# Four value tiles per visit instead of two, in the attention stage of a hybrid decoder layer

## The chip, the cores and the metric

The kernel runs on one core of a Trainium2 chip. The metric is the device time of one execution in microseconds, as the median over runs of the same program.

## The reference, cut to what matters

One decoder layer on 512 tokens of width 1024. One input projection feeds three parallel groups of heads: native sparse attention (NSA), dilated window attention and a gated linear recurrence. Their outputs are concatenated and go through one output projection, then a squared-ReLU MLP and a gated embedding. The change touches the NSA heads:

```python
p_c, _ = _softmax_masked(s_c, cmp_end[None, :] <= t[:, None])        # compressed keys
o_c = jnp.einsum('bkgqn,bknd->bkgqd', p_c.astype(dt), v_cmp)
...
o_s = jnp.einsum('bkgqjl,bkqjld->bkgqd', p_s.reshape(shp).astype(dt), v_sel)   # selected blocks
...
o_w = jnp.einsum('bkgqn,bknd->bkgqd', p_w.astype(dt), vwi)            # window
o = gi[..., 0:1] * o_c + gi[..., 1:2] * o_s + gi[..., 2:3] * o_w
```

With 512 tokens every one of the eight key blocks is selected, so the selected branch and the window branch are both causal attention over all keys, with different keys and values. There are two key/value heads with three query heads each.

## The kernel before, in words

Every engine has its own program, written out by hand, and they meet at semaphores; nothing reorders the work. TensorE's program is the one that the diff changes. The stage in question is the step `nsa` (times below from 138 to 256 us).

**Units.** The work is cut into 24 NSA units: query head `g` of its group (0 to 2), branch `b` (0 selected, 1 window), query tile `i` of 128 rows in the order 3, 0, 2, 1. Each unit holds both key/value heads `k`. Four more units, 24 to 27, are the dilated heads' query tiles. Four units with one `g` and `b` are a group; there are six, 0 to 5. A unit goes through:

- `scores(u)` (L2039) on TensorE, into one of two pairs of PSUM banks; it waits until the rows of the unit two before are out of them. For units 24 and up this is L2055 and L2064.
- VectorE (L1584; L1556 to L1564 for the dilated units) adds the distance penalty and finds the row's maximum; ScalarE takes the exponential (L986); VectorE divides by the sum (L1539, L1540).
- `transposes(u)` (L2180): up to four 128x128 tiles for each head, into bank 4 for head 0 and bank 5 for head 1. Head by head it waits for L1540 and until the last unit's transposes are out of that bank (L2176).
- ScalarE copies the transposed weights to SBUF (`t_copy`, L941).

**Value products.** `values(grp, s)` (L2192) multiplies key tile `s` of a group's transposed weights with the values of that tile and adds it up in bank 6 (`OB`), for the queries from tile `s` on: 512, 384, 256 or 128 columns. Both heads run side by side, on 64 columns of the array each. The last tile of a window group adds the compressed branch (L2196). Tile 0 waits until all four units of the group are transposed and copied, and for a selected group until VectorE has read bank 6 (`mix_lo`). Two units after the last tile, ScalarE (L964) and VectorE (L1545) split the finished bank into a high and a low part.

**The order of TensorE's program.** The loop goes over pairs of units (`first`, `first + 1`): scores of both, transposes of `first - 2`, the dense filling of both, transposes of `first - 1`, value products. The filling is other work of the layer, cut in slices: the input projection's last jobs up to unit 19, then eight products of the last stage, one for each unit from 20 to 27 (`product`, L2076). Each filling product is three matmuls of 512 columns (L1840, L1841, L1842). All of them write one bank, 7 (`FB`). The first slice of a new job waits until the last job is out of it (VectorE L1331 for the jobs here), and each `product` waits until the one before is out of it (`y_ev`, ScalarE L960).

Two kinds of pair have another order. In pair (10, 11) the compressed branch's probabilities are transposed (`turn_cmp`, L2163) into banks 4 and 5, then come the value products, and then the transposes of unit 9, which wait until ScalarE has copied banks 4 and 5 out (`ct_ev`, L977). In pairs (20, 21) to (26, 27) the order is: product of `first`, value products, transposes of `first - 1`, product of `first + 1`.

**Who else depends on it.** ScalarE's program at a unit: exponential, `t_copy(u - 2)`, then `product_copy` (L960) or a high split of weights (L778, which VectorE's low split L1219 waits for). VectorE's at a unit: rows of `u`, division of `u - 1`, then L1331 and low splits. Neither is changed.

Of the kernel before, what the change touches and what calls it, by code (L numbers as in the profile page):

```python
# [18 lines left out]
TT = SEQ // P  # L19
# [85 lines left out]
def build(nc, xn, xt, wst, gpre, gvec, gpost, pos, w2, ctab, lmask, eye, out):  # L105
# [3 lines left out]
    with ctx:  # L109
# [408 lines left out]
        NU, N_ROWS = len(units), NKV * len(units)  # L518
# [30 lines left out]
        def pieces(u):  # L549

            if NU + 2 <= u < NA:
                return [(5, 2 * (u - NU - 2)), (5, 2 * (u - NU - 2) + 1)]
            n = u - 6
            return [(n // TT, n % TT)] if 0 <= n < 5 * TT else []

        QB = PB[4:] + PB[:4]
        DOB = (0, 1, 2)
# [1277 lines left out]
        def _(pe):  # L1835
# [56 lines left out]
            for step in steps:  # L1892
                if step[0] == "gemm":
# [22 lines left out]
                    if g in H_PANELS:  # L1916
                        b, part = (g - 6) // 4, (g - 6) % 4
# [71 lines left out]
                elif step[0] == "state_mm":  # L1989
# [3 lines left out]
                    for j in range(2):  # L1993
                        for i in range(TT):
                            for cp, h in QUAD:
                                s = slice(cp * HGC, (cp + 1) * HGC)
# [4 lines left out]
                elif step[0] == "hg_values":  # L2001
                    pe.wait_ge(ps_ev, 2)
                    for j in range(2):
                        for i in range(TT):
                            for cp, h in QUAD:
                                s, c = slice(cp * HGC, (cp + 1) * HGC), slice(j * P + h * HD, j * P + (h + 1) * HD)
# [18 lines left out]
                elif step[0] == "nsa":  # L2025

                    def scores(u):

                        g, b, i = units[u]
                        if u < 2:  # L2030
                            pe.wait_ge(*evac_of(last_plain(SPREAD[0] - 1 + u)))
                            pe.wait_ge(*evac_of(last_scaled(SPREAD[0] - 1 + u)))
                        if u >= 2:
                            pe.wait_ge(s_ev, NKV * (u - 1))
                        if u == C_SCORES + 1:
                            pe.wait_ge(cs_add, 2)
                        for k in range(NKV):
                            r = slice(k * HD, (k + 1) * HD)
                            mm(PB[2 * (u % 2) + k][:, 0:(i + 1) * P], T[r, Q0 + g, i * P:(i + 1) * P],  # L2039
                               T[r, (KS, KW)[b], 0:(i + 1) * P], start=True, stop=True).then_inc(s_mm, 1)  # L2040
# [5 lines left out]
                    def near_scores(u):  # L2046

                        i = u - NU
                        q, a = slice(i * P, (i + 1) * P), P if i == 0 else 0
                        pe.wait_ge(s_ev, NKV * (u - 1))  # L2050
                        if i == 0:
                            pe.wait_ge(*evac_of(last_plain(len(jobs))))
                            pe.wait_ge(*evac_of(last_scaled(len(jobs))))
                        for hh, p, bank in heads_of(u):
                            mm(bank[:, a:256], T[p, DQ0, q],  # L2055
                               T[p, DK0, i * P + a - P:(i + 1) * P], start=True, stop=True)

                    def far_scores(u):

                        i = u - NU  # L2060
                        for g in range(1, 3):
                            for r in range(DIL):
                                for hh, p, bank in heads_of(u):
                                    last = mm(bank[32 * r:32 * r + 32, 128 + g * P:256 + g * P],  # L2064
                                              T[p, DQ0 + g, i * P + r:(i + 1) * P:DIL], T[p, DK0 + g, r:SEQ:DIL],
                                              start=True, stop=True)
                                    if g == 2 and r == DIL - 1:
                                        last.then_inc(s_mm, 1)
# [58 lines left out]
                    def cmp_mlp():  # L2127
                        pe.wait_ge(small_in, 48)
                        pe.wait_ge(ch_done, 1)
                        for k in range(NKV):  # L2130
                            for j in range(2):
                                mm(PB[OB][k * HD:(k + 1) * HD, 0:NC], w2s[:, 0, j, :], CH[:, 0, j, k * NC:(k + 1) * NC],
                                   start=(j == 0), stop=(j == 1))
                        for k in range(NKV):
                            for j in range(2):
                                last = mm(PB[OB][0:NC, 128 + k * HD:128 + (k + 1) * HD],
                                          CH[:, 1, j, k * NC:(k + 1) * NC], w2s[:, 1, j, :], start=(j == 0), stop=(j == 1))
                        last.then_inc(c2_mm, 1)

                    def cmp_scores():  # L2140
                        pe.wait_ge(c2_ev, 4)
                        pe.wait_ge(s_ev, NKV * C_SCORES)
                        for g in range(NG):
                            for k in range(NKV):
                                r = slice(k * HD, (k + 1) * HD)
                                last = mm(PB[k][32 * g:32 * g + NCP, :], kcT[r, :], T[r, Q0 + g, :], start=True, stop=True)
                                if g == NG - 1:
                                    last.then_inc(cs_rows, 1)

                    def cmp_scores_turn():  # L2150
                        for k in range(NKV):
                            pe.wait_ge(cs_copy, k + 1)
                            for i in range(TT):
                                last = nc.tensor.transpose(PB[k][:, i * 96:(i + 1) * 96], CSR[0:96, k, i * P:(i + 1) * P],
                                                           ident_s[0:96, 0:96])
                            last.then_inc(cs_mm, 1)
# [10 lines left out]
                    def transposes(u):  # L2167
                        i = tile_of(u)
                        blocks = range(i + 1) if u < NU else range(1 if i == 0 else 0, 4)
                        for k in range(NKV):  # L2170
                            n = NKV * u + k
                            pe.wait_ge(p_done, n + 1)
                            if u == 0:
                                pe.wait_ge(hgo_ev, 2)
                            else:
                                pe.wait_ge(t_ev, n - 1)  # L2176
                            if u == C_TURN - 2:
                                pe.wait_ge(ct_ev, k + 1)
                            for j in blocks:
                                last = nc.tensor.transpose(PB[TRB[k]][:, j * P:(j + 1) * P],  # L2180
                                                           SR[:, n % (SRD * NKV), j * P:(j + 1) * P], ident)
                            last.then_inc(t_mm, 1)
# [18 lines left out]
                    for first in range(0, NA, 2):  # L2201
                        pair = (first, first + 1)
                        for u in pair:
                            if u < NU:
                                scores(u)
                            else:
                                near_scores(u)
                        if first >= NU:
                            for u in pair:
                                far_scores(u)  # L2210
                        if first:
                            transposes(first - 2)
                        if first == C_SCORES - 1:
                            cmp_scores()
                        for u in pair:
                            if u < NU:
                                spread(u)
                            if u == 0:
                                cmp_mlp()
                            if u == C_SCORES - 1:  # L2220
                                cmp_scores_turn()
                            if u > first and products_at(u):
                                for grp, part in pieces(first) + pieces(u):
                                    values(grp, part)
                                transposes(u - 2)
                            for n in products_at(u):
                                product(n)
                        if C_TURN in pair:
                            turn_cmp()
                            for grp, part in pieces(first) + pieces(first + 1):  # L2230
                                values(grp, part)
                        if first and not products_at(first + 1):
                            transposes(first - 1)
                        if C_TURN not in pair and not products_at(first + 1):
                            for grp, part in pieces(first) + pieces(first + 1):
                                values(grp, part)
                    transposes(NA - 2)
                    near_values(0)
# [282 lines left out]
```

## Time and profile before

| | |
|---|---|
| median of 3 runs | 691.26 us (690.38 to 692.23) |
| the profiled execution's own time | 690.27 us |
| its span, first to last instruction | 688.4 us |
| outside the span | 1.9 us |
| TensorE matmul busy | 682.5 us (99%) |
| TensorE weight loads busy | 553.0 us (80%) |
| VectorE busy | 466.2 us (68%) |
| ScalarE busy | 359.5 us (52%) |
| granted TensorE clock | 1.000 over the whole span |

Busy times are shares of the span. A matmul's record overlaps the next one's, because they are pipelined, so the distance from one start to the next tells what an instruction costs the order, and its duration does not.

### The profile page before, as it was taken

To read this page: it belongs to the slowest core of one execution; us is meant where nothing else is said; L and a number is where in the kernel's file an instruction comes from. 1 tells how busy PE (TensorE), PEld (TensorE's weight loads), DVE (VectorE), ACT (ScalarE), POOL (GpSimd) and SP (SyncE) were. 2 spreads that over 40 slices of the span, in tenths; PEclk is the share of its full clock that TensorE was granted. 3 is DMA by queue.
4 is the path that set the end of the run, shared out by engine and by line. 5 is a ranking of instruction groups with operands and counts; after the bars stand their busy time and mean duration, and the time that the engine had idled before them with its cause. 6 is when DMAs were issued, how large, how long until landed. Compare 5 with 4: busy or idle time off the path is not lost.

```text
span 688.4 us, 9921 instructions
## 1 busy us (share of the span) xinstructions
PE 682.5 (99%) x3992; PEld 553.0 (80%) x3992; DVE 466.2 (68%) x711; ACT 359.5 (52%) x574; POOL 12.3 (2%) x19
## 2 busy tenths in 40 slices
PE   9999999999999999999999999999999999999997
PEld 7889888867666678888888888888888888888886
DVE  5699965567767672382779466975679749639754
ACT  6766542665757672456654344644435443254751
POOL 1100000000000000003000000000000000000000
PEclk9999999999999999999999999999999999999999
DMA  8925333330211019213113511234123213313012
GB/s 332 362 90 181 123 124 124 122 131 16 74 59 61 2 52 358 110 61 123 62 61 124 183 62 62 67 117 183 62 68 117 76 78 123 123 61 123 22 56 108
DMA packets 15422, 76.40 MB, mean 111 GB/s; under 512 B 2000, under 2 KB 4080, under 8 KB 7824
## 3 DMA queue, kind: packets, MB, share of 16 engines
q1 hardware_dynamic: 14976, 72.92, 29.3%
q0 software_dynamic: 256, 2.84, 1.1%
q8 instruction: 32, 0.52, 0.3%
q14 instruction: 14, 0.11, 0.1%
q10 hardware_dynamic: 144, 0.00, 0.0%
HBM read 72.61 MB, written 2.10 MB: 109 GB/s over the span
## 4 chain that ended last, share of the span: by engine, by line
PE 92%; DVE 3%; issue 2%; ACT 1%; DMA 1%; SPq 0%; DVEq 0%; ACTq 0%
PE bank L1840 27%; PE bank L1842 26%; PE bank L1841 26%; PE bank L2180 3%; PE bank L2039 2%; PE bank L2192 2%; PE bank L1925 1%; PE bank L1976 1%; DMA raw<-wst 1%; DVE arena L1808 1%; PE bank L2064 1%; PE bank L2017 1%; PE bank L2196 0%; DVE Xlo L1649 0%; DVE Wlo L1641 0%
## 5 line engine op out<-in xcount | busy, mean ns | idle before, releaser
L1840 PE MATMUL bank<-Xhi,Whi 128*128 128x512 f32 (+1 forms) x480 | 187.2, 390 | 0.7 <-DVE Xlo L1372 0.4
L1842 PE MATMUL bank<-Xhi,Wlo 128*128 128x512 f32 (+1 forms) x480 | 185.6, 387 | 0.0
L1841 PE MATMUL bank<-Xlo,Whi 128*128 128x512 f32 (+1 forms) x480 | 185.5, 386 | 0.0
L1840 PE MATMUL bank<-Whi,Uhi 128*128 128x512 f32 x272 | 106.2, 390 | 0.0
L1842 PE MATMUL bank<-Whi,Ulo 128*128 128x512 f32 x272 | 106.0, 390 | 0.0
L1841 PE MATMUL bank<-Wlo,Uhi 128*128 128x512 f32 x272 | 106.0, 390 | 0.0
L1840 PEld LDWEIGHTS bank<-Xhi,Whi 128*128 128x128 f32 x480 | 90.3, 188 | 19.6 <-DVE Xlo L1372 1.0
L1842 PEld LDWEIGHTS bank<-Xhi,Wlo 128*128 128x128 f32 x480 | 90.2, 188 | 18.4
L1841 PEld LDWEIGHTS bank<-Xlo,Whi 128*128 128x128 f32 x480 | 90.3, 188 | 17.4
L778 ACT ACTIVATE Whi<-raw 128x2048 fp32r<-128x2048 f32 x26 | 49.7, 1913 | 62.5 <-PE bank L1842 57.0
L1210 DVE TENSOR_TENSOR Wlo<-raw,Whi 128x2048 fp32r<-128x2048 f32 x19 | 43.5, 2287 | 29.7 <-ACT Whi L778 29.7
L1840 PEld LDWEIGHTS bank<-Whi,Uhi 128*128 128x128 f32 x272 | 51.1, 188 | 10.7 <-issue 0.2
L1841 PEld LDWEIGHTS bank<-Wlo,Uhi 128*128 128x128 f32 x272 | 51.1, 188 | 10.6
L1842 PEld LDWEIGHTS bank<-Whi,Ulo 128*128 128x128 f32 x272 | 51.1, 188 | 10.5
L1250 DVE TENSOR_TENSOR Wlo<-arena,Whi 128x2048 fp32r<-128x2048 f32 x13 | 29.8, 2290 | 40.1 <-ACT Whi L790 40.1
L790 ACT ACTIVATE Whi<-arena 128x2048 fp32r<-128x2048 f32 x13 | 25.0, 1921 | 35.1 <-PE bank L1842 35.1
L986 ACT ACTIVATE arena<-arena 128x512 f32<-128x512 f32 (+3 forms) x56 | 32.1, 577 | 19.6 <-DVE arena L1584 14.0
L1250 DVE TENSOR_TENSOR Wlo<-raw,Whi 128x2048 fp32r<-128x2048 f32 x10 | 22.9, 2289 | 23.1 <-ACT Whi L790 23.1
L790 ACT ACTIVATE Whi<-raw 128x2048 fp32r<-128x2048 f32 x10 | 19.2, 1918 | 30.8 <-PE bank L1842 27.9
L798 ACT ACTIVATE arena<-bank 128x512 f32<-128x512 f32 x28 | 16.5, 588 | 35.0 <-PE bank L1842 35.0
L1840 PE MATMUL bank<-Whi,Xhi 128*128 128x512 f32 (+1 forms) x88 | 33.7, 383 | 0.0
L1842 PE MATMUL bank<-Whi,Xlo 128*128 128x512 f32 (+1 forms) x88 | 33.0, 375 | 0.0
(262 smaller groups left out, 967.3 us busy)
## 6 DMA issues: line engine op xcount, KB each, us to landing
raw<-wst SPq DMA_DIRECT2D x42, 1024.0 KB, 4.8
arena<-wst SPq DMA_DIRECT2D x16, 1024.0 KB, 4.8
arena<-ctab POOLq DMA_DIRECT2D x1, 2624.0 KB, 9.4
arena<-xt SPq DMA_DIRECT2D x8, 256.0 KB, 6.2
arena<-xn SPq DMA_DIRECT2D x4, 512.0 KB, 10.3
arena<-xn SPq DMA_DIRECT2D x1, 2048.0 KB, 7.9
out<-arena SPq DMA_DIRECT2D x7, 256.0 KB, 2.0
arena<-gpost SPq DMA_DIRECT2D x2, 512.0 KB, 7.3
```

What stands on the lines that cost most here:

```text
L778: nc.scalar.activation(Whi[:, wsl(g), :], raw[:, g % 2, :], ACT.Copy).then_inc(hi_done, 1)
L790: nc.scalar.activation(Whi[:, (n + 1) % 2, :], source, ACT.Copy).then_inc(use_hi, 1)
L798: nc.scalar.activation(U[:, f, :], QB[v % 4][:, :], ACT.Relu).then_inc(f_relu, 1)
L986: nc.scalar.activation(sr, sr, ACT.Exp, bias=mneg[:, n:n + 1], scale=-1.0, accum_out=den[:, n:n + 1]).then_inc(p_exp, 1)
L1210: nc.vector.tensor_tensor(Wlo[:, wsl(g), :], raw[:, g % 2, :], Whi[:, wsl(g), :].bitcast(fp32), ALU.subtract).then_inc(lo_done, 1)
L1250: V2.tensor_tensor(Wlo[:, (n + 1) % 2, :], use_ready(q, name)[1], Whi[:, (n + 1) % 2, :].bitcast(fp32), ALU.subtract).then_inc(use_lo, 1)
L1840: mm(out_ap, w[0], x[0], start=start, stop=False, **kw)
L1841: mm(out_ap, w[0], x[1], start=False, stop=False, **kw)
L1842: return mm(out_ap, w[1], x[0], start=False, stop=stop, **kw)
L2039: mm(PB[2 * (u % 2) + k][:, 0:(i + 1) * P], T[r, Q0 + g, i * P:(i + 1) * P], T[r, (KS, KW)[b], 0:(i + 1) * P], start=True, stop=True).then ...
L2180: last = nc.tensor.transpose(PB[TRB[k]][:, j * P:(j + 1) * P], SR[:, n % (SRD * NKV), j * P:(j + 1) * P], ident)
L2192: last = mm(PB[OB][k * HD:(k + 1) * HD, s * P:SEQ], V[:, (VS, VW)[b], s, k * HD:(k + 1) * HD], PT[:, grp % 2, k, s, s * P:SEQ], start=(b = ...
```

## The change

The calls `pieces(u)` in TensorE's program, which give the value products that belong to a unit, become calls of `at_once(u)`. Where a pair of units had two key tiles of a group, every second pair now has all four, and the pairs between have none. Groups 0, 2, 3 and 4 take all four at the place where tiles 0 and 1 stood: pairs (6, 7), (14, 15), (18, 19) and (22, 23). Group 1 takes them where tiles 2 and 3 stood, in pair (12, 13), and pair (10, 11) has none. Group 5, at units 26 and 27, has all four in one visit in both versions. The programs of the other engines still go by `pieces`.

```diff
@@ -552,6 +552,12 @@
                 return [(5, 2 * (u - NU - 2)), (5, 2 * (u - NU - 2) + 1)]
             n = u - 6
             return [(n // TT, n % TT)] if 0 <= n < 5 * TT else []
+
+        def at_once(u):
+
+            if u >= NU + 2:
+                return pieces(u)
+            return [(grp, part) for grp, s in pieces(u) if s == 2 * (grp == 1) for part in range(TT)]
 
         QB = PB[4:] + PB[:4]
         DOB = (0, 1, 2)
@@ -2220,19 +2226,19 @@
                             if u == C_SCORES - 1:
                                 cmp_scores_turn()
                             if u > first and products_at(u):
-                                for grp, part in pieces(first) + pieces(u):
+                                for grp, part in at_once(first) + at_once(u):
                                     values(grp, part)
                                 transposes(u - 2)
                             for n in products_at(u):
                                 product(n)
                         if C_TURN in pair:
                             turn_cmp()
-                            for grp, part in pieces(first) + pieces(first + 1):
+                            for grp, part in at_once(first) + at_once(first + 1):
                                 values(grp, part)
                         if first and not products_at(first + 1):
                             transposes(first - 1)
                         if C_TURN not in pair and not products_at(first + 1):
-                            for grp, part in pieces(first) + pieces(first + 1):
+                            for grp, part in at_once(first) + at_once(first + 1):
                                 values(grp, part)
```

## Rows read from the trace of the kernel before

**Rows 1.** The page: the shares by engine of the chain that ended last.

```profile
PE 92%; DVE 3%; issue 2%; ACT 1%; DMA 1%; SPq 0%; DVEq 0%; ACTq 0%
```

**Rows 2.** Timeline of PE, pairs (6, 7) to (8, 9); columns: start, length, instructions.

```profile
174.50 1.73 PE L2192 MATMUL bank<-arena 128*64 128x512 f32 x8
176.15 1.35 PE L2039 MATMUL bank<-arena 64*128 64x512 f32 x8
...
181.44 0.87 PE L2192 MATMUL bank<-arena 128*64 128x256 f32 x8
182.25 1.35 PE L2039 MATMUL bank<-arena 64*128 64x384 f32 x8
```

**Rows 3.** Timeline of PE: four tiles in one visit, in pair (26, 27).

```profile
244.76 2.37 PE L2192 MATMUL bank<-arena 128*64 128x512 f32 x16
247.06 1.07 PE L2196 MATMUL bank<-arena 32*64 32x512 f32 x4
```

**Rows 4.** Timeline of PE: transposes behind filling, then scores, in pair (4, 5).

```profile
157.97 0.39 PE L1842 MATMUL bank<-Whi,Xlo 128*128 128x512 f32 x1
158.20 0.38 PE L2180 MATMUL bank<-ident_s,arena 128*128 128x128 f32 x2
158.51 1.35 PE L2039 MATMUL bank<-arena 64*128 64x512 f32 x8
```

**Rows 5.** Timeline of PE, pairs (10, 11) and (12, 13).

```profile
188.19 1.73 PE L2192 MATMUL bank<-arena 128*64 128x512 f32 x8
189.84 0.44 PE L2180 MATMUL bank<-ident_s,arena 128*128 128x128 f32 x2
190.21 1.35 PE L2039 MATMUL bank<-arena 64*128 64x512 f32 x8
...
192.12 0.48 PE L1840 MATMUL bank<-Xhi,Whi 128*128 128x512 f32 x1
```

**Rows 6.** Timeline of ACT, 180 to 192 us.

```profile
182.00 1.91 ACT L778 ACTIVATE Whi<-raw 128x2048 fp32r<-128x2048 f32 x1
...
187.92 1.08 ACT L977 ACTIVATE arena<-bank 96x512 f32<-96x512 f32 x2 [0.93 <-PE bank L2163]
```

**Rows 7.** Timeline of DVE, 180 to 192 us.

```profile
183.95 1.23 DVE L1219 TENSOR_TENSOR Wlo<-raw,Whi 128x1024 fp32r<-128x1024 f32 x1 [2.07 <-ACT Whi L778]
...
189.94 0.68 DVE L1331 SCALAR_TENSOR_TENSOR arena<-bank,arena 128x512 f32<-128x512 f32 x1
```

**Rows 8.** Timeline of PE, pair (20, 21).

```profile
217.22 1.35 PE L2039 MATMUL bank<-arena 64*128 64x512 f32 x8
...
220.37 0.40 PE L1842 MATMUL bank<-Whi,Wlo 128*128 128x512 f32 x1
...
222.50 0.66 PE L2180 MATMUL bank<-ident_s,arena 128*128 128x128 f32 x4
222.91 0.48 PE L1840 MATMUL bank<-Whi 128*128 128x512 f32 x1
```

**Rows 9.** Timeline of ACT, pair (20, 21).

```profile
220.54 0.84 ACT L941 ACTIVATE arena<-bank 128x384 f32<-128x384 f32 x2
221.28 0.59 ACT L960 ACTIVATE arena<-bank 128x512 f32<-128x512 f32 x1
```

**Rows 10.** Timeline of PE and of ACT, pair (24, 25).

```profile
236.35 0.40 PE L1842 MATMUL bank<-Whi,Wlo 128*128 128x512 f32 x1
...
237.89 0.48 PE L1840 MATMUL bank<-Whi 128*128 128x512 f32 x1
...
236.97 0.59 ACT L960 ACTIVATE arena<-bank 128x512 f32<-128x512 f32 x1
```

**Rows 11.** The chain in order of time: a copy by ACT, and PE waiting for it.

```profile
253.36 0.60 ACT arena L937
254.00 0.66 PE bank L2087 x8
```

**Rows 12.** Instructions of L2180: durations in ns (least, median, most).

```profile
L2180 PEld LDWEIGHTS bank<-ident_s,arena x150: 137/140/145, 149.9 to 252.9; 128*128 128x128 f32 x150
```

## The prediction

> **What bounds the kernel now.** I read the page first: TensorE is busy 99% of the span (the table above) and the chain that ended last is 92% TensorE [rows 1]. So the order of TensorE's own instructions sets the end, and an edit is worth what it changes in the distances between their starts, or in waits of TensorE. The timeline of TensorE, pair by pair, then shows what each visit to the value products costs, and the timelines of ScalarE and VectorE beside it show when the things that TensorE asks for were ready. There the reader is to look for copies that end while value products run: these products are cover.
>
> **What the change does.** The same matmuls run, in the same order within a group. Five of six groups are visited once instead of twice. Nothing is added on another engine and no DMA moves. Each step is read as start to start.
>
> *The visit itself.* Two tiles, then two tiles: 174.50 to 176.15 is 1.65, 181.44 to 182.25 is 0.81 [rows 2]; together 2.46 us. Four tiles in one visit: 244.76 to 247.06, 2.30 us [rows 3]. Transposes followed by scores without a visit: the second tile starts 0.11 after the first and the scores 0.20 after that (0.31 in all, 158.20 to 158.51) [rows 4]; the time from the products' last start to the scores is inside the 1.65 and 0.81. What is left to know is the step from transposes to products; taken as the 0.20 of the step to scores, it cancels. A visit saved is worth 0.15 us where it stood between transposes and scores. Where it stood between filling and transposes (pairs 20 and 24) the transposes can start 0.23 behind filling (157.97, 158.20) [rows 4]; those pairs are worked out from their own starts below.
>
> The Trainium skill, page "TensorEngine Tiling (Array Packing)", section "Key Properties", says that changing the tiling mode drains TensorE. These rows agree: value products use 64 columns of the array, scores 64 rows, transposes all of it, and 0.09 of each 0.20 is beyond the 0.11 step. By that rule alone the change could only gain; that case is the first rival below.
>
> *What the visits covered.* This is where the sum turns. I go through the pairs that lose their visit and ask what TensorE meets next.
>
> Pairs (8, 9) and (16, 17): next are the scores of the following pair, whose banks VectorE had freed well before by its timeline, even with the 0.65 us by which the visit in the pair before grows. No wait. Each of groups 0 and 2: -0.15 us.
>
> Pair (10, 11): next come the transposes of unit 9. They need the banks that `turn_cmp` has just filled, head by head. ScalarE's two copies run from 187.92 to 189.00 [rows 6], right behind the transposes that they read, and the visit at 188.19 to 189.84 [rows 5] covered them. Without it the transposes of unit 9 could start at 188.1 to 188.2 (the visit's start less the same step of 0.20 puts the last `turn_cmp` instruction at 187.99, and a transpose follows 0.11 to 0.20 later), and scores of unit 12 at about 188.45. But head 1's copy ends at 189.00. TensorE starts 0.04 us behind such an end (253.36 + 0.60 = 253.96, and 254.00) [rows 11], so head 1's tile goes at 189.04 and scores(12) at 189.24, where they were at 190.21 [rows 5]: -0.97, and 0.8 us of it is lost to waiting. Pair (12, 13) then takes four tiles for two: 2.30 - 0.80 = +1.50. Group 1 so far: +0.53 us.
>
> Behind it stands a second, smaller wait. The first filling slice of unit 12 (192.12) needs bank 7, which VectorE's L1331 leaves at 189.94 + 0.68 = 190.62 [rows 5, 7]. VectorE is back to back from L1219 at 183.95 to there, and L1219 waited for ScalarE's L778 (182.00 + 1.91 = 183.91) [rows 6, 7], which stands behind the copies of unit 7. Those transposes come 0.65 us later, because four tiles now stand in pair (6, 7); L778 and all behind it move by about 0.5 (bounds 0.45 to 0.65). Bank 7 is then free at 190.62 + 0.5 + 0.04 = 191.16, and TensorE is there at 192.12 - 0.97 - 0.15 = 191.00: a wait of 0.16, between 0.1 and 0.3. Group 1: +0.69 us. What is queued behind both waits is TensorE's whole order.
>
> Pair (20, 21): its visit (tiles 2, 3 and the compressed branch) stood between product 0 and the transposes of unit 19. Four tiles in pair (18, 19) cost there 0.65 more (2.30 - 1.65), and the compressed branch 1.00 (a length of 1.07 less the overlap of 0.07) [rows 3]: +1.65. In pair (20, 21), counted from scores(20) at 217.22, filling's last matmul is at 220.37; the transposes would be at 220.60 and, as four tiles step 0.11 each and filling takes no switch (0.41 after a visit [rows 8], less 0.05 for the switch into the second tile), product 1 at 220.96, not at 222.91 [rows 8]. But head 0's transposes need bank 4, which ScalarE copies from 220.54, done with both at 221.38, and product 1 needs bank 7, which L960 leaves at 221.28 + 0.59 = 221.87 [rows 9]. This ScalarE chain (two exponentials, copies of unit 18, L960) starts from scores(20) through VectorE, with an idle ScalarE before it, so it moves with the scores and can't be ahead of them. Product 1 goes at 221.91: -1.00, and 0.95 is lost to waiting. Group 3: +0.65 us.
>
> Pair (24, 25): the same with less at stake. Visit 4 costs +0.65 in pair (22, 23). Product 5 could go at 236.35 + 0.23 + 0.36 = 236.94 but needs bank 7, which L960 leaves at 236.97 + 0.59 = 237.56; it goes at 237.60 for 237.89 [rows 10]: -0.29, and 0.66 is lost. Group 4: +0.36 us.
>
> Sum: -0.15 + 0.69 - 0.15 + 0.65 + 0.36 = +1.40 us. Everything after the stage is driven by TensorE and moves as a whole; no transfer ends a wait there, so nothing absorbs it. In the profiled execution: 690.27 + 1.4 = 691.7 us, a span of 689.8. That execution is 1.0 us under the median of the runs shown; on the median the forecast is 691.26 + 1.4 = **692.7 us**.
>
> *Bounds.* No operation here is without a row. Unknown is what a wait costs beside its length: between 0 and one exposed weight load (0.14 us for a transpose's tile [rows 12]) at six places (two heads each in three pairs), so 0 to +0.8 us. The VectorE delay gives -0.1 to +0.15.
>
> **Rivals.**
>
> *Only the visits count (13 in 100).* The waits were satisfied before TensorE came, or ScalarE runs earlier than I read. Then groups 0 and 2 give 0.15 each, group 1 188.45 - 190.21 + 1.50 = -0.26, group 3 1.65 - 1.95 = -0.30, group 4 0.65 - 0.95 = -0.30: -1.16 us, **690.1**. This is also what the rule of the mode switches would give. Against it: at three places a copy's end in the rows lies after the moment at which TensorE would arrive.
>
> *Only the filling pairs stall (10 in 100).* If the `turn_cmp` copies got done before TensorE came, group 1 would be at -0.26: +0.45 us, **691.7**. Against it: the copies start only when the transposes that feed them end, and nothing moves them ahead.
>
> *The clock falls in one of the gaps (5 in 100), slower.* The trace grants 1.00 of the 2.4 GHz all along (the table above); my stops are up to 0.95 us. If the granted clock went to its lower level of 1.2 GHz behind such a stop, twelve filling matmuls would take twice their time; they start 0.23 apart (157.97, 158.20) [rows 4], so 2.8 us: +1.4 + 2.8, **695.5**. It decides from about 1 us of such time on, because then the sum passes 2.07 us. For it speaks only that the stage before has no stop of that length; against it, that the work around the stops goes on as densely as before.
>
> **How the numbers follow.** About 0.3% (2.07 us) is what a measurement of this kernel can tell from no change. The forecast's case has 72 in 100: 692.7, by the bounds 692.3 to 693.8, and the median of a few runs moves by up to 0.9 us either way (690.38 to 692.23 shown). The range is 690.8 to 694.6: it leaves out most of the first rival and the clock case. Slower by over 0.3% means over 693.33: 5 for the clock and about 15 of the forecast's 72, by the exposed weight loads and the measurement. Faster by over 0.3% would need 689.19, below any case: 3 for a gain that I don't see. The rest, 77, is within.
>
> **What would show it.** In the profile after: the total of weight loads and matmuls unchanged in count; one visit of sixteen instructions in each of pairs (6, 7), (12, 13), (14, 15), (18, 19), (22, 23), 2.30 us each; a stop of TensorE before the transposes of unit 9 that ends with L977, of about 0.8 us in two parts; stops before the transposes of unit 19 and before product 1 that end with L941 and L960, 0.95 together; 0.66 before product 5. TensorE's busy time in the stage would hold and the stage grow by 1.4 us. Wrong I would be if those stops are absent or shorter by more than a third, if the VectorE chain is pushed further than 0.65 so that more waits open behind pair (12, 13), or if the granted clock leaves 1.00.

## The result, and the profile after

The changed kernel takes 692.20 us in the median of 21 runs (691.51 to 692.71), the kernel before 690.56 us in 21 runs beside it (690.04 to 692.23). The ratio is 1.0023 with a 95% interval of 1.0018 to 1.0029: 1.6 us slower, less than the 0.3% that I called measurable with few runs, and clear of zero with this many. The forecast was +1.4 us, and 692.7 us in all. That 692.7 lies only 0.5 above the measured median is in part luck: the median of three runs from which it started, 691.26, was 0.7 above the one of 21, and the difference was 0.24 short.

The profiled execution took 692.64 us with a span of 690.7 us, at a granted clock of 1.000. Its span is 2.3 us longer than that of before. 0.65 us of this arose ahead of the stage, in work that both kernels share, and is scatter: in the eleven traces of the experiments the stage begins between 158.33 and 159.44. The transposes of unit 1, ahead of scores(4), start at 158.85, for 158.20 before [rows 4]. So the lengths below are those of the stage, from that instruction to the start of the last near values (L2087, L2093 after): 253.19 - 158.20, 95.00 us by the unrounded starts, before and 255.58 - 158.85 = 96.73 us after, **+1.73 us**. Lines after the diff's first part have moved by 6: L2180 is now L2186, L2192 L2198, L977 L983. A bracket at the end of a row gives how long the engine sat idle before it, and what ended that.

The page after, first the chain's shares by engine, then TensorE's own waits from the view of who waited for whom (total, times, longest):

```profile
PE 91%; DVE 4%; ACT 2%; issue 2%; DMA 1%; SPq 0%; DVEq 0%; ACTq 0%
```

```profile
PE bank L1910 <- POOL arena L745: 1.0, 1, 1.0
PE bank L2186 <- ACT arena L983: 0.6, 2, 0.4
PE bank L1846 <- DVE Wlo L1216: 0.4, 1, 0.4
PE bank L2186 <- ACT arena L947: 0.4, 1, 0.4
```

ScalarE has come into the chain with 2% for 1% [rows 1], and TensorE has two waits that it didn't have: for L983, the copies of what `turn_cmp` wrote, and for L947, the copies of transposed weights. The wait for L1216 is part of what lies ahead of the stage. The timeline of TensorE of the kernel after, pairs (6, 7) to (8, 9), beside [rows 2]:

```profile
174.84 0.38 PE L2186 MATMUL bank<-ident_s,arena 128*128 128x128 f32 x2
175.15 2.37 PE L2198 MATMUL bank<-arena 128*64 128x512 f32 x16
```

One visit of sixteen instructions, 2.31 us to the scores at 177.46, as read in [rows 3]. Then pair (10, 11) and (12, 13), TensorE, ScalarE and VectorE of the kernel after, beside [rows 5 to 7]:

```profile
187.72 1.03 PE L2169 MATMUL bank<-ident_s,arena 128*96 128x128 f32 x8
189.15 0.30 PE L2186 MATMUL bank<-ident_s,arena 128*128 128x128 f32 x1 [0.40 <-ACT arena L983]
189.63 0.30 PE L2186 MATMUL bank<-ident_s,arena 128*128 128x128 f32 x1 [0.18 <-ACT arena L983]
189.86 1.35 PE L2045 MATMUL bank<-arena 64*128 64x512 f32 x8
191.15 0.87 PE L2186 MATMUL bank<-ident_s,arena 128*128 128x128 f32 x6
191.94 0.47 PE L1846 MATMUL bank<-Xhi,Whi 128*128 128x512 f32 x1
```

```profile
183.17 1.91 ACT L784 ACTIVATE Whi<-raw 128x2048 fp32r<-128x2048 f32 x1
...
188.41 1.08 ACT L983 ACTIVATE arena<-bank 96x512 f32<-96x512 f32 x2 [0.26 <-PE bank L2169]
```

```profile
191.11 0.69 DVE L1337 SCALAR_TENSOR_TENSOR arena<-bank,arena 128x512 f32<-128x512 f32 x1
```

The reader is to see two things. The transposes of unit 9 go one by one, each after one of L983's two copies, where a visit of 1.65 us stood. And the first filling slice starts at 191.94, 0.14 us behind the end of L1337 (191.11 + 0.69 = 191.80), which frees bank 7: the second wait. L784 starts at 183.17, 1.17 later than before, which is 0.52 with the 0.65 of the start taken off; L1337 ends 1.18 later, 0.53 likewise.

Pair (20, 21), TensorE and ScalarE of the kernel after, beside [rows 8, 9]:

```profile
220.07 1.35 PE L2045 MATMUL bank<-arena 64*128 64x512 f32 x8
221.36 0.87 PE L2186 MATMUL bank<-ident_s,arena 128*128 128x128 f32 x6
...
223.22 0.40 PE L1848 MATMUL bank<-Whi,Wlo 128*128 128x512 f32 x1
224.01 0.78 PE L2186 MATMUL bank<-ident_s,arena 128*128 128x128 f32 x4 [0.39 <-ACT arena L947]
224.87 0.47 PE L1846 MATMUL bank<-Whi 128*128 128x512 f32 x1
```

```profile
221.97 0.72 ACT L992 ACTIVATE arena<-arena 128x512 f32<-128x512 f32 x1 [4.66 <-DVE arena L1590]
...
223.40 0.84 ACT L947 ACTIVATE arena<-bank 128x384 f32<-128x384 f32 x2
224.13 0.59 ACT L966 ACTIVATE arena<-bank 128x512 f32<-128x512 f32 x1
```

ScalarE had been idle for 4.66 us before it could begin: its chain hangs on the scores of unit 20. Product 1 (224.87) starts 0.15 us behind the end of L966 (224.72). Pair (24, 25), TensorE and ScalarE of the kernel after, beside [rows 10]:

```profile
238.94 0.40 PE L1848 MATMUL bank<-Whi,Wlo 128*128 128x512 f32 x1
239.42 0.79 PE L2186 MATMUL bank<-ident_s,arena 128*128 128x128 f32 x4
240.29 0.47 PE L1846 MATMUL bank<-Whi 128*128 128x512 f32 x1
```

```profile
238.81 0.85 ACT L947 ACTIVATE arena<-bank 128x384 f32<-128x384 f32 x2
239.55 0.60 ACT L966 ACTIVATE arena<-bank 128x512 f32<-128x512 f32 x1
```

Product 5 starts at 240.29, 0.14 behind L966's end (239.55 + 0.60 = 240.15). The transposes before it stand 0.48 behind filling's last matmul, where 0.23 is the step without a wait: they too wait, for L947's first copy (done at 239.28). The prediction had no wait there; product 5 would have stood at bank 7 anyway.

### The profile page after: what moved, and what is told of

Its sections match the earlier page's. It is cut to its first block, busy times and chain, and to the rows that moved or that the text cites. A ratio compares the mean times of both kernels' runs of the same rounds, so it can differ in the third digit from the quotient of the medians.

```text
span 690.7 us, 9921 instructions
## 1 busy us (share of the span) xinstructions
PE 683.2 (99%) x3992; PEld 553.0 (80%) x3992; DVE 466.7 (68%) x711; ACT 359.3 (52%) x574; POOL 12.3 (2%) x19
## 4 chain that ended last, share of the span: by engine, by line
PE 91%; DVE 4%; ACT 2%; issue 2%; DMA 1%; SPq 0%; DVEq 0%; ACTq 0%
PE bank L1846 26%; PE bank L1848 26%; PE bank L1847 26%; PE bank L2186 3%; PE bank L2045 2%; PE bank L2198 2%; PE bank L1931 1%; PE bank L1982 1%; DMA raw<-wst 1%; DVE arena L1814 1%; PE bank L2070 1%; PE bank L2023 1%; DVE Wlo L1216 0%; PE bank L2202 0%; DVE Xlo L1655 0%
## 5 line engine op out<-in xcount | busy, mean ns | idle before, releaser
L784 ACT ACTIVATE Whi<-raw 128x2048 fp32r<-128x2048 f32 x26 | 49.8, 1914 | 62.1 <-PE bank L1848 57.0
L1216 DVE TENSOR_TENSOR Wlo<-raw,Whi 128x2048 fp32r<-128x2048 f32 x19 | 43.5, 2288 | 29.7 <-ACT Whi L784 29.7
```

The source lines that it names most:

```text
L784: nc.scalar.activation(Whi[:, wsl(g), :], raw[:, g % 2, :], ACT.Copy).then_inc(hi_done, 1)
L1216: nc.vector.tensor_tensor(Wlo[:, wsl(g), :], raw[:, g % 2, :], Whi[:, wsl(g), :].bitcast(fp32), ALU.subtract).then_inc(lo_done, 1)
```

## The experiments

All runs are timed against the kernel before on the same chip, 11 runs to 27 or 33. Their intervals are about 0.09% wide to either side (0.6 us), so the time alone tells few of them apart; the stage's length in each trace does. Where groups are at two and two in two kernels, the scores up to there start at the same offsets within 0.05 us. The table has everything; the sections below say what was asked.

| kernel | ratio (95%) | stage, us | against 95.00 |
|---|---|---|---|
| the whole change | 1.0023 (1.0018 to 1.0029) | 96.73 | +1.73 |
| groups 0 and 2 | 0.9994 (0.9985 to 1.0003) | 94.65 | -0.35 |
| group 1 | 1.0010 (1.0001 to 1.0019) | 95.80 | +0.80 |
| group 3 | 1.0010 (1.0001 to 1.0018) | 95.77 | +0.77 |
| group 4 | 1.0010 (1.0001 to 1.0019) | 95.46 | +0.46 |
| all, `turn_cmp` early | 1.0024 (1.0016 to 1.0033) | 96.71 | +1.71 |
| group 1, `turn_cmp` early | 1.0003 (0.9994 to 1.0011) | 95.17 | +0.17 |
| groups 0, 1 (early), 2 | 0.9995 (0.9986 to 1.0004) | 94.62 | -0.38 |
| groups 3, 4 three and one | 1.0003 (0.9994 to 1.0012) | 95.23 | +0.23 |
| all, 3 and 4 three and one | 1.0013 (1.0004 to 1.0022) | 95.86 | +0.86 |
| 0, 1 (early), 2, and 3 late | 1.0000 (0.9991 to 1.0008) | 94.93 | -0.07 |
| group 3, bank 7 copied first | 1.0017 (1.0008 to 1.0026) | 96.21 | +1.21 |

### One part alone: groups 0 and 2, group 1, group 3, group 4

```diff
-            return [(grp, part) for grp, s in pieces(u) if s == 2 * (grp == 1) for part in range(TT)]
+            return [(grp, part) for grp, s in pieces(u) for part in (range(TT * (s == 2 * (grp == 1))) if grp in (0, 2) else (s,))]
```

with `(1,)`, `(3,)` and `(4,)` for `(0, 2)` in the other three.

> Only groups 0 and 2 take their four tiles in one visit; groups 1, 3 and 4 stay at two and two. Theory (a lost visit costs only where it covered a wait, and these two covered none): scores of the pair after the lost visit come 0.15 us earlier against before in each of the two places, no new stop of TensorE, 0.3 us faster in all, a ratio of 0.9996. One small remainder: the delayed high split of weights shifts VectorE by about 0.5 us, and bank 7 may be free a little late, at the first filling slice of unit 12; it stays hidden here, since the visit of pair (10, 11) is kept. Rival (joining visits is itself dear, wherever it stands, for instance because scores of the next pair come later): about a third of the +1.6 us of the whole change for these two of five groups, so +0.6 us.

> Only group 1 takes its four tiles in one visit, in pair (12, 13), and pair (10, 11) has none. Theory: the transposes of unit 9 wait for the copies of banks 4 and 5, about 0.8 us in two parts, and the group costs 0.65 us net (the whole change's trace shows +0.82 for this group, of which 0.16 is the late bank 7, and that wait should shrink or go here, because group 0's visit no longer pushes the high split of weights). Ratio about 1.0009. Rival (visits alone count): 0.15 to 0.25 us faster.

> Only group 3 takes its four tiles in one visit, in pair (18, 19). Theory: between product 0 and product 1 TensorE now waits for ScalarE's copies, first at the transposes of unit 19, then for bank 7, 0.95 us or a little more in all: +0.7 us against before, ratio 1.0010. Rival (visits alone count): 0.3 us faster.

> Only group 4 takes its four tiles in one visit, in pair (22, 23). Theory: product 5 waits for bank 7 and goes only 0.2 to 0.3 us earlier than before, while the visit before it is 0.65 longer: +0.4 us, ratio 1.0006. Rival (visits alone count): 0.3 us faster. If the four single changes add up, the five groups give -0.3 + 0.65 + 0.7 + 0.4 and the interplay of groups 0 and 1 the rest of the +1.6 us.

Groups 0 and 2 make the stage 0.35 us shorter with no new stop in the trace: joining visits is not dear in itself. Scores(10) and (12) start 0.16 earlier against the first transposes than before, those from unit 18 on 0.32. Group 1 costs 0.80 (0.65 expected), with the stop at the transposes of unit 9 (0.58 us of idle array); scores(14) come 0.70 later, and the last 0.1 gathers in small steps of the filling behind. The second wait is gone here, as expected: the first filling slice of unit 12 starts 0.63 behind its transposes, as before. Group 3 costs 0.77 (0.7 expected) and group 4 0.46 (0.4), each with its stop in the pair that lost its visit. The four sum to +1.68 us of the +1.73: the parts nearly add up, and the interplay of groups 0 and 1 is small. The rival by which only the visits count is out for groups 1, 3 and 4 by 0.8 to 1.1 us each.

### The first wait taken away: `turn_cmp` ahead of the filling of unit 11

```diff
                         for u in pair:
+                            if u == C_TURN:
+                                turn_cmp()
                             if u < NU:
                                 spread(u)
...
                         if C_TURN in pair:
-                            turn_cmp()
```

> The whole change, with turn_cmp moved ahead of the filling of unit 11, so that 2.8 us of filling stand between it and the transposes of unit 9. Lengths are those of the stage, from its first transposes to the last near values: 95.00 us before, 96.73 with the change. Simple theory (the wait for L977's copies is worth its 0.6 to 0.8 us): 96.0, the time back to +0.9 us. Theory as the prediction's second wait has it: VectorE is late behind the high split, so the time won before scores(12) is lost again before the first filling slice of unit 12 (division of unit 10, then bank 7, free only by L1331); the slice starts where it did, the stage stays at 96.7 within 0.1, and only the place of the stop moves.

The stage is 96.71: nothing won, as the theory of the second wait said. The timelines of TensorE and VectorE of this run:

```profile
188.49 0.30 PE L2186 MATMUL bank<-ident_s,arena 128*128 128x128 f32 x1
188.97 0.30 PE L2186 MATMUL bank<-ident_s,arena 128*128 128x128 f32 x1 [0.17 <-ACT arena L983]
189.20 1.35 PE L2045 MATMUL bank<-arena 64*128 64x512 f32 x8
190.48 1.02 PE L2186 MATMUL bank<-ident_s,arena 128*128 128x128 f32 x6
191.64 0.47 PE L1846 MATMUL bank<-Xhi,Whi 128*128 128x512 f32 x1
```

```profile
190.81 0.68 DVE L1337 SCALAR_TENSOR_TENSOR arena<-bank,arena 128x512 f32<-128x512 f32 x1
```

The scores come 0.37 earlier against the stage's start than in the whole change, and the slice behind them starts once more 0.15 behind the end of L1337 (191.49). Ahead of that slice the transposes of unit 10 are held for 0.15 us as well (1.02 for 0.87), by the division L1546. What I had not foreseen is that the transposes of unit 9 still wait for L983 here, both heads (head 0 starts 0.40 behind filling's last matmul, for 0.23 without a wait): ScalarE's copies stand behind its exponentials of unit 10, and these behind VectorE, which the delayed split has made late. So the gain at this place was even smaller than I had reckoned, and lost all the same.

### The same with group 1 alone

The edit is the one above, on the kernel with group 1 alone.

> Only group 1 at once, with turn_cmp ahead of the filling of unit 11. Here no visit of group 0 delays the high split, so VectorE is half a microsecond earlier. Theory of the two waits: without the stop at the transposes of unit 9 TensorE would reach the first slice of unit 12 at 190.37 (in the time of the trace of before) and bank 7 is free at 190.66, so the slice goes 1.46 earlier and the visit is 1.50 longer: the stage is 95.05 to 95.1, against 95.80 for group 1 alone, and a stop of about 0.3 stands before that slice. Theory of one wait only: 94.75.

95.17 us, for 95.80 with group 1 alone: 0.63 of the 0.80 us come back, and the stop has moved to the first slice of unit 12 (0.14 us of idle array, for bank 7). TensorE and VectorE of this run:

```profile
191.52 0.47 PE L1846 MATMUL bank<-Xhi,Whi 128*128 128x512 f32 x1
```

```profile
190.69 0.68 DVE L1337 SCALAR_TENSOR_TENSOR arena<-bank,arena 128x512 f32<-128x512 f32 x1
```

I had 95.05 to 95.1 with two waits and 94.75 with one. With the run before it this shows that what group 0 does to VectorE decides what the first wait is worth: 0.02 us with it, 0.63 without.

### Group 1 early, where its products are the cover

Group 1 takes all its tiles in pair (10, 11). Its compressed part needs the copies of `turn_cmp`, and gets a wait for them.

```diff
-            return [(grp, part) for grp, s in pieces(u) if s == 2 * (grp == 1) for part in range(TT)]
+            return [(grp, part) for grp, s in pieces(u) for part in (range(TT * (s == 0)) if grp in (0, 1, 2) else (s,))]
...
                         if b == 1 and s == TT - 1:
+                            if g == 0:
+                                pe.wait_ge(ct_ev, NKV)
```

> Groups 0, 1 and 2 at once, but group 1 in pair (10, 11), where it covers the copies of turn_cmp, with a wait for these copies ahead of its compressed part (they are over long before). Groups 3 and 4 stay at two and two. Theory (what counts is the cover, then the number of visits): three visits less and no stop, 0.16 each: a stage of 94.5, 0.5 us faster than before, a ratio of 0.9993. Rival (a visit of four tiles delays what the other engines need): some of it lost to a stop at units 12 or 13, 95.0 or more.

94.62 us and a ratio of 0.9995 (0.9986 to 1.0004): the shortest of the versions, no new stop, the last transposes of `turn_cmp` covered by 3.3 us. The timeline of TensorE of this run:

```profile
187.47 1.04 PE L2169 MATMUL bank<-ident_s,arena 128*96 128x128 f32 x8
188.44 2.38 PE L2198 MATMUL bank<-arena 128*64 128x512 f32 x16
190.74 1.07 PE L2204 MATMUL bank<-arena 32*64 32x512 f32 x4
191.75 0.44 PE L2186 MATMUL bank<-ident_s,arena 128*128 128x128 f32 x2
```

By its trace it beats the kernel before by 0.38 us, 0.12 short of the 0.5 expected; the time can't tell the two apart. By the starts of the scores groups 0, 1 and 2 give 0.16, 0.13 and 0.13 (0.42 from unit 18 on, where groups 0 and 2 alone give 0.32), and 0.04 is lost again by the end, where groups 0 and 2 alone stand at 0.35.

### How much cover is enough: three tiles, then one

```diff
+            at = {g: (0, 0, 2, 2) for g in range(5)}
+            at[3] = at[4] = (0, 0, 0, 2)
+            return [(grp, part) for grp, s in pieces(u) for part in range(TT) if s == at[grp][part]]
```

> The whole change, but groups 3 and 4 take three tiles in the first visit and the last one (with the compressed branch for group 3) in the second. Theory of cover by dose: in pair (20, 21) 1.5 us of products are left between product 0 and product 1, more than the 1.0 needed, so group 3 is back at 0 from +0.77; in pair (24, 25) 0.47 us are left where 0.7 was lost, so product 5 goes when bank 7 is free, as with group 4 alone, while the visit before it is only 0.43 longer: +0.24 from +0.46. Stage 95.7 to 95.8, +0.75 us. Rival (the lost visits as such cost): each visit kept gives the same, and the stage is 95.5.

As the diff shows, the kernel was not the one that this text describes: groups 0, 1 and 2 are at two and two in it. Against before, then, its stage is 95.23, and 0 for group 3 with +0.24 for group 4 makes 95.24. The second try has the groups as meant:

```diff
+            at = ((0, 0, 0, 0), (2, 2, 2, 2), (0, 0, 0, 0), (0, 0, 0, 2), (0, 0, 0, 2))
+            return [(grp, part) for grp, s in pieces(u) for part in range(TT) if s == at[grp][part]]
```

> What the run before this was meant to be: groups 0, 1 and 2 as in the whole change, groups 3 and 4 with three tiles in the first visit and the last in the second. (That run had groups 0, 1 and 2 at two and two, so its numbers stand against before: a stage of 95.23, where 95.00 + 0 for group 3 + 0.24 for group 4 makes 95.24.) Theory of cover by dose: the stage is 96.73 - 0.77 - 0.46 + 0.24 = 95.74, no stop in pair (20, 21), ratio 1.0011. Rival (the lost visits as such cost): 95.5.

95.86, with no stop in pair (20, 21). That is 0.12 above my 95.74 and 0.36 above the rival's 95.5. Of the 0.12, 0.05 is that groups 3 and 4 cost 1.18 in the whole change (96.73 - 95.00 less the 0.55 that has gathered by scores(18)) and not the 1.23 of their single runs, and 0.04 is that scores(18) stand at +0.59 here; the rest is too small to assign. The timeline of TensorE of the second try:

```profile
222.77 0.44 PE L2199 MATMUL bank<-arena 128*64 128x128 f32 x4
223.14 1.07 PE L2203 MATMUL bank<-arena 32*64 32x512 f32 x4
224.15 0.66 PE L2187 MATMUL bank<-ident_s,arena 128*128 128x128 f32 x4
```

One tile and the compressed part, 1.4 us between product 0 and the transposes, cover a wait of 1.0; the transposes follow at once. Where less is left than the wait, as in pair (24, 25), only a part comes back: product 5 still waits for bank 7 (239.80, 0.15 behind the copy's end at 239.65), and group 4 costs about 0.25 for 0.46, the first visit being 0.22 shorter. The rival has 0 for it.

### Cover at one place is missing at another: group 3 late

Group 3 takes all its tiles in pair (20, 21); pair (18, 19) has none. The rest is as with the early groups.

```diff
+            return [(grp, part) for grp, s in pieces(u) for part in (range(TT * (s == 2 * (grp == 3))) if grp in (0, 1, 2, 3) else (s,))]
```

> The early groups again (0, 1 in pair (10, 11), 2), and group 3 at once in pair (20, 21), where its products stand between product 0 and the transposes of unit 19. The wait for ScalarE is then covered by 3.3 us. But pair (18, 19) has no visit: by the trace of the early groups product 0 could start at 217.47, and the low split of its weights (the second half, on VectorE) ends at 217.89. Theory of cover: a stop of 0.4 to 0.5 before product 0, against one visit less at 0.15: stage 94.9, 0.3 longer than 94.62. Rival (one visit less is 0.15 less): 94.5.

94.93, 0.31 more than the early groups without it, with a visit less. TensorE and VectorE of this run:

```profile
216.56 0.88 PE L2186 MATMUL bank<-ident_s,arena 128*128 128x128 f32 x6
217.67 0.50 PE L1846 MATMUL bank<-Whi 128*128 128x512 f32 x1 [0.23 <-DVE Wlo L1225]
```

```profile
216.40 1.22 DVE L1225 TENSOR_TENSOR Wlo<-raw,Whi 128x1024 fp32r<-128x1024 f32 x1
```

Product 0 starts 0.05 behind the end of the low split of its weights (217.62), half a microsecond after it could. The visit in pair (18, 19) had covered that.

### The order of ScalarE's copies

```diff
+                        if u == P_FROM:
+                            product_copy(0)
                         if u >= 2 and not copies_first(u):
                             t_copy(u - 2)
-                        for n in products_at(u):
+                        for n in products_at(u)[u == P_FROM:]:
                             product_copy(n)
```

on the kernel with group 3 alone.

> Only group 3 at once in pair (18, 19), and ScalarE copies product 0 out of bank 7 before it copies the transposes of unit 18, instead of after. If only the bank 7 copy (y_ev) held TensorE up in pair (20, 21), product 1 would go earlier by up to 0.5 us and the stage fall from 95.77 to about 95.3. My theory says that both copies stand in one chain behind the scores of unit 20: the transposes of unit 19 now wait for the later copies of unit 18 (done at 4.9 us behind scores(20)), and product 1 follows them at 5.1 to 5.2, 0.3 to 0.4 later than now: stage 96.1.

96.21, 0.44 more than 95.77. TensorE and ScalarE of this run:

```profile
224.32 0.79 PE L2188 MATMUL bank<-ident_s,arena 128*128 128x128 f32 x4 [1.16 <-DVE arena L1548]
224.87 0.48 PE L1848 MATMUL bank<-Whi 128*128 128x512 f32 x1
```

```profile
223.20 0.60 ACT L966 ACTIVATE arena<-bank 128x512 f32<-128x512 f32 x1 [0.17 <-PE bank L1850]
223.69 0.87 ACT L947 ACTIVATE arena<-bank 128x384 f32<-128x384 f32 x2
```

Bank 7 is free at 223.80, and product 1 doesn't go before 224.87: it stands behind the transposes, and they wait for L947's first copy (223.69 + 0.49, and 0.15 more). The view names VectorE's L1548 as the one waited for, but that had long been done; the wait is for two things, and the copy is the later one. So both copies belong to one chain, and freeing bank 7 alone gives nothing.

## Why the prediction was right, point by point

**The visit itself** was right: 2.30 us for four tiles, and each visit lost between transposes and scores is worth 0.16 us (predicted 0.15), with groups 0 and 2 alone at -0.35 for the two and after them in the whole change too (-0.16 and -0.11). The rule of the Trainium skill, page "TensorEngine Tiling (Array Packing)", section "Key Properties", that a switch of mode drains TensorE, agrees with these groups; as a forecast of the whole it fell, since it knows nothing of who waits.

**The lost cover** was right at each of the three places: the waits that it named, in the order given, and one more that it had not, at the transposes of unit 23 in pair (24, 25), which changed nothing. By steps, from the traces of before and after with the 0.65 us of the start taken off: groups 0 and 2 -0.27 (predicted -0.30), group 1 +0.82 (+0.69), group 3 +0.75 (+0.65), group 4 +0.43 (+0.36), together +1.73. The single runs give 0.80, 0.77 and 0.46. That the cover is the cause is shown by dose (three and one: the stop goes where 1.4 us are left, and stays in part where 0.5 are), and by group 1 put where its products are the cover, where it gains 0.13 by scores(14).

**The second wait of group 1**, behind the delayed high split, was right in place and size: VectorE 0.53 late (predicted 0.5), the slice held 0.16 us longer behind its transposes than before. The size is right in part because both of its ends came 0.13 later than predicted, each behind a step of 0.14 in place of 0.04: in the time of before, TensorE was ready for the slice at 191.13 (predicted 191.00) and started it at 191.29 (191.16). That it would take over what the first wait gives back is shown by the run with `turn_cmp` early. The prediction's second rival had left this wait out: its +0.45 lets group 1 gain 0.26 once the `turn_cmp` copies are done in time, but by the prediction's own numbers bank 7 would have held the slice until 191.16 all the same, and the sum would have stayed at +1.40.

**The mis-sized term** is the step from a copy's end to TensorE's start. I took 0.04 us from [rows 11] and named an exposed weight load as the bound. The rows after have 0.14 to 0.15 at all of these places: head 1 of unit 9 (189.49 to 189.63), bank 7 (191.80 to 191.94), product 1 (224.72 to 224.87), product 5 (240.15 to 240.29). One such step sets the pace in each of the three groups (bank 7 in group 1, where it is the later wait, product 1 in group 3, product 5 in group 4), 0.1 us each: about 0.3 us of the 0.33 that +1.40 lacked of +1.73. The bounds had room for it, as 0 to 0.8.

Some sums behind the range don't hold as they stand. The bounds 692.3 and 693.8 are 0.2 to 0.3 wider than their terms give (692.6 and 693.6), the range's lower end 690.8 is 0.6 under 692.3 less the 0.9 for the measurement, the 3 in 100 for a gain belong to none of the four cases, which already make 100, and the clock case passes 2.07 us from 0.67 us on and not from 1. None of it touches the +1.40.

**The clock** stayed at 1.00, also through the 1.16 us of idle array in the run that copies bank 7 first, so that rival had no part.

## What to carry to other kernels

Where an engine never stands still, ask of each block in its order what it covers before moving it: the work between a write to a bank and the next use of that bank is not idle filler, even if another engine is long done most of the time. Joining two visits saves the switch (0.16 us here) and costs the whole wait that the second one hid (0.7 to 1.0 us); the bundle belongs at the place with the longest wait behind it, if the place that it leaves hid none (group 3 late lost 0.48 us that way). A wait taken away is worth only the distance to the next one, which may hang on something the same change has delayed.

## What the runs showed of the hardware

A wait of TensorE does not always end the same time after its releaser. The weight loads of the kernel after, around the transposes of unit 9:

```profile
189.12 0.14 PEld L2186 LDWEIGHTS bank<-ident_s,arena 128*128 128x128 f32 x1 [0.62 <-issue]
189.60 0.14 PEld L2186 LDWEIGHTS bank<-ident_s,arena 128*128 128x128 f32 x1 [0.34 <-issue]
```

The second load starts 0.11 us behind the end of the copy (189.49) and the matmul 0.03 behind the load. In [rows 11] the matmul starts 0.04 behind the copy. The trace shows a difference in how TensorE waits. Where the code waits for two semaphores, the later one in the code stands in an instruction of its own, 0.05 us long, ahead of the weight load, and the load carries the first (at unit 9, with three, it carries the first and the extra instruction the other two). The timeline's rows leave such instructions out, but the trace holds them; here they start at 189.04 and 189.53, each 0.04 behind a copy's end, and the loads 0.08 behind them. So the 0.14 is the same 0.04, then the extra instruction, then the load, with 0.03 to its matmul. At every place with 0.14 to 0.15 the late one was the extra instruction's (L983's, L947's or bank 7's). Where the late one is the load's own, as in [rows 11] and at product 0 of the run with group 3 late (0.05 behind L1225), the start follows in 0.04 to 0.05. At these two places there is no extra instruction directly ahead; at one place early in the kernel after there is one, done 0.6 us before, and the load's own semaphore is late (VectorE's L1378, done at 13.21): TensorE starts at 13.27, 0.05 behind. So which of two waits is written last may be worth 0.1 us; no run changed that alone.
